# Layer 0's two left-over tokens of each pair of steps share one full expert gather, and GpSimd queues two weight slabs behind the last one

### What is the reference?

```python
for layer in range(2):                      # SEQ 256, D 1024, float32
    h = rms_norm(x, mix_norm[layer])
    x = x + (parallel_gmlp_mla(h, ...) if layer == 0 else conformer_conv(h, ...))   # causal conv, width 31
    h = rms_norm(x, ffn_norm[layer])
    x = x + peer_layer(h, w_q[layer], sub_keys[layer], expert_u[layer], expert_v[layer])

def peer_layer(h, w_q, sub_keys, expert_u, expert_v):   # 8 heads, 16 of 16384 experts per head and token
    q = (h @ w_q).reshape(T, 8, 2, 128)
    s = einsum('thcd,chnd->thcn', q, sub_keys)
    top_s, top_i = top_k(s, 16)                         # then the best 16 of the 16 x 16 sums
    idx, gate = best 16 experts, softmax of their sums
    act = gelu(einsum('thkd,td->thk', expert_u[idx], h))
    return einsum('thk,thkd->td', gate * act, expert_v[idx])
```

### Which lines change?

In layer 0 the 2 left-over tokens of an even step have their 64 rows in the lower half of the partitions and those of the odd step behind it in the upper half of one gather of 128 rows, at the end of the odd step: 15 gathers in an even step and 16 in an odd one, all full, 62 in the layer. Indices and gates of the left-over tokens are therefore copied by ScalarE into a column that both steps share, and the tokens' slots 62 and 63 are filled with tokens 60 and 61 once more, so that the upper half finds them. The scratch for splitting h moves with the numbering of the buffers. SyncE no longer loads slabs 8 and 9 of pw1: GpSimd queues both as one DMA (1 MB) behind layer 0's last gather, and SyncE's wait stands ahead of slab 10; the formula of the gather waited for is the same (second from the end), which is now a full gather with a full one behind it.

```diff
-GATHERS = [-(-n // PER_GATHER) for n in TOKENS]
+FULL = [n // PER_GATHER for n in TOKENS]
+PAIRED = TOKENS[0] % PER_GATHER
+PAIR_AT = TOKENS[0] - PAIRED
+POOL_SLABS = 2
+def last_two(layer, step):
+    return layer == 0 and step % 2 == 1
 def begun(layer, step):
-    return layer * STEPS * GATHERS[0] + step * GATHERS[layer]
+    return layer * (STEPS * FULL[0] + STEPS // 2) + step * FULL[layer] + (step // 2 if layer == 0 else 0)
+        def by_pool(n):
+            return 0 <= n - first["pw1"] - PW1_EARLY < POOL_SLABS
         def gathers(layer, step):
-            return [(begun(layer, step) + q, q) for q in range(GATHERS[layer])]
+            return [(begun(layer, step) + q, q) for q in range(FULL[layer] + last_two(layer, step))]
 # SyncE
-                if n == first["pw1"] + PW1_EARLY:
+                if n == first["pw1"] + PW1_EARLY + POOL_SLABS:
                     g = begun(1, 0) - 2
                     sp.wait_ge(S(f"uv_landed{g % UV}"), 16 * (g // UV + 1))
...
+                if by_pool(n):
+                    continue
 # GpSimd
-            pool.tensor_copy(x_win[:, :, :], x_all[:, :, 0:SLOT]).then_inc(S("x_kept"), 1)
+            pool.tensor_copy(x_win[:, :, 0:WIN], x_all[:, :, 0:WIN])
+            pool.tensor_copy(x_win[:, :, WIN:SLOT], x_all[:, :, PAIR_AT:WIN]).then_inc(S("x_kept"), 1)
-                        r = gather_rows(layer, q)
-                        pool.indirect_dma_start(uv[n % UV][0:r, :], None, t[f"uv{layer}"],
-                                                bass.IndirectOffsetOnAxis(ap=idx[0:r, sg, q:q + 1], axis=0)
+                        pool.indirect_dma_start(uv[n % UV][:, :], None, t[f"uv{layer}"],
+                                                bass.IndirectOffsetOnAxis(ap=idx[:, sg, q:q + 1], axis=0)
                                                 ).then_inc(S(f"uv_landed{n % UV}"), 16)
...
+                if layer == 0:
+                    n = first["pw1"] + PW1_EARLY
+                    pool.wait_ge(S("slab_used"), n + POOL_SLABS - RING)
+                    at = n % RING
+                    pool.dma_start(ring[:, at:at + POOL_SLABS, :], t["pw1"][PW1_EARLY:PW1_EARLY + POOL_SLABS].rearrange("k p c -> p k c")
+                                   ).then_inc(S("slabs_pooled"), 16)
 # ScalarE
+            def by_column(to, of, step, ready):
+                sg, n = STEPS * layer + step, FULL[layer]
+                if layer == 0:
+                    half = slice(0, P // 2) if step % 2 == 0 else slice(P // 2, P)
+                    both = sg + 1 - step % 2
+                    act.activation(to[half, both, n:n + 1], of[half, n:n + 1], ACT.Copy)
+                act.activation(to[:, sg, 0:n], of[:, 0:n], ACT.Copy).then_inc(ready, 1)
```

More of the change, by code:

```diff
@@ L158, in build @@
         ident = sb("ident", [P, P])
+        ident_twice = sb("ident_twice", [P, P])
         ones = sb("ones", [P, P])
@@ L266, in build @@
         y_tok = part(BLOCK)
-        h_three = shaped(uv[H_AT][:, 0:2 * KC * PARTS * STACK], (2, KC, PARTS * STACK))
-        rest = [uv[REST_AT][0:PARTS * STACK, i * D:(i + 1) * D] for i in range(2)]
+        h_three = [shaped(uv[(begun(layer, 0) + H_AT) % UV][:, 0:2 * KC * PARTS * STACK], (2, KC, PARTS * STACK)) for layer in range(2)]
+        rest = [[uv[(begun(layer, 0) + REST_AT) % UV][0:PARTS * STACK, i * D:(i + 1) * D] for i in range(2)] for layer in range(2)]
         part = carve(scratch, 2832)
@@ L325, in last_of @@
             return n
-        def gather_rows(layer, q):
-            return TOPK * SIDE * (min(TOKENS[layer], PER_GATHER * (q + 1)) - PER_GATHER * q)
+        def by_pool(n):
+            return 0 <= n - first["pw1"] - PW1_EARLY < POOL_SLABS
         def gathers(layer, step):
-            return [(begun(layer, step) + q, q) for q in range(GATHERS[layer])]
+            return [(begun(layer, step) + q, q) for q in range(FULL[layer] + last_two(layer, step))]
         def block_end(name, b):
@@ L426, in _ @@
                                pattern=[[-1, P]], channel_multiplier=1).then_inc(S("c_ident"), 1)
+            pool.wait_ge(S("c_ident"), 1)
+            of, to = (v.rearrange("p (t k) -> p t k", k=SLOT) for v in (ident, ident_twice))
+            pool.tensor_copy(to[:, :, 0:WIN], of[:, :, 0:WIN])
+            pool.tensor_copy(to[:, :, WIN:SLOT], of[:, :, PAIR_AT:WIN]).then_inc(S("c_ident"), 1)
             for k in range(HALF):
@@ L490, in _ @@
                                 pool.wait_ge(S("wv_ready"), begun(before // STEPS, before % STEPS))
[L491 to L494, removed]
+                            n_full = FULL[layer]
+                            f = pool.tensor_tensor(gate_w[:, sg % 2, 0:n_full * COLS].rearrange("p (q k) -> p q k", k=COLS),
+                                                   gate_t[:, sg, 0:n_full].unsqueeze(2).broadcast_to([P, n_full, COLS]),
+                                                   tok_mask[0].unsqueeze(1).broadcast_to([P, n_full, COLS]), ALU.mult)
+                            if last_two(layer, step):
+                                f = pool.tensor_tensor(gate_w[:, sg % 2, n_full * COLS:], gate_t[:, sg, n_full:].broadcast_to([P, COLS]),
+                                                       tok_mask[1], ALU.mult)
+                            f.then_inc(S("gate_spread"), 1)
+                if layer == 0:
[4 more added lines that the diff above has]
+                                   ).then_inc(S("slabs_pooled"), 16)
         def slab_ready(pe, n):
-            pe.wait_ge(S(f"slab_landed{n % RING}"), 16 * (n // RING + 1))
+            if by_pool(n):
+                pe.wait_ge(S("slabs_pooled"), 16)
+            else:
+                pe.wait_ge(S(f"slab_landed{n % RING}"), 16 * sum(not by_pool(m) for m in range(n % RING, n + 1, RING)))
         def keep_warm(pe, n, where, cols=256):
@@ L547, in turn @@
                 cols = slice(c * P, (c + 1) * P)
-                a = pe.transpose(bank[6 + blk % 2][:, cols], block_out[:, blk % 2, cols], ident[:, :])
+                if name == "w_out":
+                    a = pe.matmul(bank[6 + blk % 2][:, cols], block_out[:, blk % 2, cols], ident_twice[:, :], start=True, stop=True)
+                else:
+                    a = pe.transpose(bank[6 + blk % 2][:, cols], block_out[:, blk % 2, cols], ident[:, :])
             a.then_inc(S("turned"), 1)
@@ L564, in stacks @@
                     for c in range(KC):
-                        a = pe.transpose(wide[i][0:PARTS * STACK, c * P:(c + 1) * P], h_three[:, i, c, :], ident[:, :])
+                        a = pe.transpose(wide[i][0:PARTS * STACK, c * P:(c + 1) * P], h_three[layer][:, i, c, :], ident[:, :])
                     a.then_inc(S("stacked"), 1)
@@ L843, in _ @@
             multiply(pe, "w_out", 0, cat, range(4, KC))
+            pe.wait_ge(S("c_ident"), 2)
             turn(pe, "w_out", 0)
@@ L923, in indices @@
                 act.wait_ge(S("idx_by_expert"), sg + 1)
-                act.activation(idx[:, sg, :], bank[3][:, 0:GROUPS], ACT.Copy).then_inc(S("idx_ready"), 1)
+                by_column(idx, bank[3][:, 0:GROUPS], step, S("idx_ready"))
             def gates(step):
@@ L928, in gates @@
                 act.wait_ge(S("gate_by_expert"), sg + 1)
-                act.activation(gate_t[:, sg, :], bank[3][:, GROUPS:2 * GROUPS], ACT.Copy).then_inc(S("gate_ready"), 1)
+                by_column(gate_t, bank[3][:, GROUPS:2 * GROUPS], step, S("gate_ready"))
             def split(i, n):
@@ L938, in split @@
                         act.wait_ge(S("stack_factor"), layer + 1)
-                    act.activation(rest[i][:, :], wide[i][0:rows, :], ACT.Copy, scale=stack_r[0:rows, i:i + 1])
+                    act.activation(rest[layer][i][:, :], wide[i][0:rows, :], ACT.Copy, scale=stack_r[0:rows, i:i + 1])
                     act.activation(stack[i][:, :], wide[i][0:rows, :], ACT.Copy, scale=stack_r[0:rows, i:i + 1]).then_inc(S("part0"), 1)
@@ L942, in split @@
                     act.wait_ge(S(f"rest{n - 1}"), 2 * layer + i + 1)
-                    act.activation(stack[i][0:rows, :], rest[i][0:rows, :], ACT.Copy).then_inc(S(f"part{n}"), 1)
+                    act.activation(stack[i][0:rows, :], rest[layer][i][0:rows, :], ACT.Copy).then_inc(S(f"part{n}"), 1)
             if layer:
@@ L959, in act_peer @@
             for i in range(2 - layer):
-                act.activation(h_three[:, i, :, :].rearrange("p c (m k) -> p c m k", k=STACK),
+                act.activation(h_three[layer][:, i, :, :].rearrange("p c (m k) -> p c m k", k=STACK),
                                h_win[:, :, i * STACK:(i + 1) * STACK].unsqueeze(2).broadcast_to([P, KC, PARTS, STACK]),
@@ L1287, in peer @@
                         dve.wait_ge(S(f"part{n}"), 2 * layer + i + 1)
-                        dve.tensor_tensor(rest[i][0:rows, :], rest[i][0:rows, :], stack[i][0:rows, :], ALU.subtract).then_inc(S(f"rest{n}"), 1)
```

(7 more changed lines are left out.)

### Where does the old version spend its time?

One profiled execution on the slowest core, in us unless ns is written; L12 is line 12 of the kernel. 1 busy time (PEld: TensorE's weight loads), 2 busy tenths in 40 slices (PEclk: granted clock), 3 DMA queues, 4 the chain that ended last, 5 costly groups with the idle time before them and its releaser, 6 DMA issues.

```text
span 472.2 us, 5864 instructions; the slowest of 8 cores (459.6 to 472.2 us)
## 1 busy us (share of the span) xinstructions
PE 364.5 (77%) x2051; PEld 132.7 (28%) x2051; DVE 252.4 (53%) x699; ACT 141.6 (30%) x383; POOL 116.0 (25%) x180
## 2 busy tenths in 40 slices
PE   6999798688796789767777786789967667676665
PEld 4433454443121112111111111258746311111100
DVE  1734642834944675347643433348548887663443
ACT  2154442652421141111411111153544424141111
POOL 2201000160333332323322321006502443323300
PEclk9999988868867655667675757789985775555555
DMA  7999999989999999999999999689998999999993
GB/s 196 321 328 329 333 325 322 313 238 319 337 326 285 322 325 330 276 325 339 330 334 282 314 341 334 158 242 305 347 335 309 318 328 346 339 342 337 340 329 165
DMA packets 27598, 145.96 MB, mean 309 GB/s; under 512 B 3248, under 2 KB 3632, under 8 KB 15408
## 3 DMA queue, kind: packets, MB, share of 16 engines
q0 software_dynamic: 13600, 98.57, 64.5%
q1 hardware_dynamic: 13824, 47.00, 30.6%
q10 hardware_dynamic: 144, 0.02, 0.0%
HBM read 145.44 MB, written 0.13 MB: 308 GB/s over the span
## 4 chain that ended last, share of the span: by engine, by line
DMA 47%; PE 25%; DVE 11%; issue 9%; ACT 5%; POOL 2%; SPq 0%; DVEq 0%; POOLq 0%; ACTq 0%
DMA sb_arena<-uv,sb_idx 45%; PE wide L525 8%; DVE sb_junk L1254 5%; PE bank L650 5%; DMA sb_ring<-w_in 2%; PE bank L706 2%; PE wide L633 1%; PE bank L708 1%; POOL sb_arena L482 1%; PE bank L723 1%; ACT sb_wv L1001 1%; PE wide L548 1%; PE bank L762 1%; PE wide L762 1%; ACT sb_acts L994 1%
## 5 line engine op out<-in xcount | busy, mean ns | idle before, releaser
L1254 DVE SCALAR_TENSOR_TENSOR sb_junk<-wide,sb_arena 128x1024 bf16<-128x1024 f32 x96 | 117.5, 1224 | 141.7 <-DMA sb_arena<-uv,sb_idx 98.3
L650 PE MATMUL bank<-sb_arena,sb_wv 128*64 128x512 f32 (+1 forms) x512 | 133.6, 743 | 74.6 <-ACT sb_wv L1001 74.1
L482 POOL DMA_INDIRECT sb_arena<-uv,sb_idx x96 | 92.6, 964 | 264.5 <-PE bank L650 179.9
L633 PE MATMUL wide<-sb_stack,sb_sel 96*128 96x512 bf16 x192 | 83.5, 532 | 0.0
L994 ACT ACTIVATE sb_acts<-sb_dots 128x1 f32<-128x1 f32 x96 | 19.6, 204 | 204.9 <-DVE sb_junk L1254 204.9
L650 PEld LDWEIGHTS bank<-sb_arena,sb_wv 128*64 128x64 f32 (+1 forms) x512 | 22.5, 155 | 144.0 <-ACT sb_wv L1001 140.2
L525 PE MATMUL wide<-sb_ring,sb_h_win 128*32 128x128 f32 (+2 forms) x640 | 47.5, 345 | 6.3 <-ACT sb_stack L940 4.7
L633 PEld LDWEIGHTS wide<-sb_stack,sb_sel 96*128 96x128 bf16 x192 | 12.5, 107 | 95.9 <-issue 81.1
L525 PEld LDWEIGHTS wide<-sb_ring,sb_h_win 128*64 128x64 f32 (+1 forms) x640 | 34.1, 146 | 15.5 <-ACT sb_stack L940 5.2
L1001 ACT ACTIVATE sb_wv<-sb_gate_w,sb_acts 128x4 f32<-128x4 f32 x96 | 28.7, 299 | 3.2
L373 POOL TENSOR_TENSOR sb_arena<-sb_arena,sb_consts 128x992 f32<-128x992 f32 x4 | 8.7, 2164 | 36.7 <-DVEq L1506 36.7
(11 more groups left out here) (257 smaller groups left out, 368.0 us busy)
## 6 DMA issues: line engine op xcount, KB each, us to landing
sb_ring<-w_q SPq DMA_DIRECT2D x32, 512.0 KB, 19.8
sb_ring<-pw SPq DMA_DIRECT2D x24, 512.0 KB, 15.9
sb_ring<-w_in SPq DMA_DIRECT2D x8, 512.0 KB, 16.4
sb_ring<-w_out SPq DMA_DIRECT2D x8, 512.0 KB, 19.6
sb_ring<-w_in SPq DMA_DIRECT2D x8, 336.0 KB, 8.8
sb_arena<-uv,sb_idx POOLq DMA_INDIRECT x96, 21.1
sb_ring<-mla_w_uq SPq DMA_DIRECT2D x3, 384.0 KB, 16.6
sb_ring<-mla_w_ukv SPq DMA_DIRECT2D x2, 512.0 KB, 18.3
```

Source lines behind the costliest of these rows:

```text
L482: pool.indirect_dma_start(uv[n % UV][0:r, :], None, t[f"uv{layer}"], bass.IndirectOffsetOnAxis(ap=idx[0:r, sg, q:q + 1], axis=0)).then_inc ...
L633: a = pe.matmul(wide[n % 2][:, cols], sel[:, col * P:(col + 1) * P], stack[which][:, cols], start=True, stop=True)
L650: a = pe.matmul(bank[0][tile * slots:(tile + 1) * slots, 0:width], wv[:, n % WV, at:at + slots], uv[n % UV][:, D + width * tile:D + width ...
L1254: dve.scalar_tensor_tensor(out=junk[:, :], in0=wide[n % 2][:, :], scalar=1.0, in1=uv[n % UV][:, 0:D], op0=ALU.mult, op1=ALU.mult, accum_ou ...
```

### What were the times without the change?

| | us |
|---|---|
| median of 3 runs (lowest to highest) | 469.02 (468.58 to 472.72) |
| the profiled execution, its own time | 473.99 |
| its span on the profiled core 1, the slowest | 472.2 |
| spans of the eight cores | 459.6 to 472.2 |
| TensorE busy in the span | 364.5 (77%) |
| VectorE busy | 252.4 (53%) |
| ScalarE busy | 141.6 (30%) |
| GpSimd busy | 116.0 (25%) |

### What was expected?

The prediction took layer 0's gathers to be bound by the DMA engines. Step ends were to give 4.5 to 6 us, plus 2, less 1.5: about 6 us, so 463.0 us, range 458.0 to 467.5.

### What happened to the run time?

New time over old: 0.9869, so faster.

| | before | after |
|---|---|---|
| median, 6 runs each (us) | 471.64 | 465.21 |
| lowest to highest | 468.58 to 473.45 | 464.90 to 466.54 |
| ratio, with its 95% interval | | 0.9869 (0.9834 to 0.9904) |
| spans of the cores in the profiled execution | 459.6 to 472.2 | 453.8 to 463.2 |

A second comparison on another chip gave 0.9892 (0.9863 to 0.9922), 460.36 against 465.55 us. In some executions the cores of one die ran at a lower clock and longer; the ratios leave these executions out, and where a trace is of such an execution, only the other die's cores are read.

A forecast was written before the change was run, and what follows sets the result against it.

The forecast's parts named there:

- A half gather takes the time of a full one: Layer 0's step ends: 12 us moved 0.53 MB, or 1.6 us, too little, so 64 rows take about a full gather's time.
- the rival, that the dips belong to the change of step: Layer 0's step ends: the dips stay, the last full gather competes with slabs and lands 3 us later, giving 472 us.
- 1.5 us at each of three step ends, and as much for the fourth: Layer 0's step ends: 4.5 us back from three, as much for the fourth if its tail share goes: 4.5 to 6.
- The two slabs fill a hole and are worth little: End of layer 0: GpSimd's two slabs fill 1 MB, 3 us, of a nearly idle 7 us; given little.
- Up to 2 us for the straggler: Layer 0's tail: up to 2 us may come if the straggling gather, a consequence of uneven halves, goes too.
- less 1 to 2 us for the last gather: End of layer 0: 1 to 2 us may be lost as a full last gather shares the engines with the slabs.
- less 0.4 us in ScalarE: ScalarE's added copies: 0.4 us may be lost.
- the convolution runs at TensorE's pace: Convolution after layer 0: TensorE sets its pace and layer 1's first gather waits for indices, so earlier slabs give little.

### Why was the prediction right, and which of its terms were not?

The time predicted was 463.0 us (458.0 to 467.5), 6 us less than the 469.02 known then; measured were 465.21 against 471.64, 6.4 us less, and 5.2 us less on a second chip. So the direction and the size held. The time itself came out 2.2 us above the forecast, as the kernel before took 471.64 us in six runs instead of the 469.02 of the three known then.

The main cause: layer 0 has 62 gathers in place of 64, and in this stage, bound by the DMA engines, a gather costs about 3.1 us whether it fetches 128 rows or 64 into partitions 0 to 63. The number that shows it: when the four gathers of 64 rows were made full in the kernel before, 2.1 MB more, the time stayed the same (ratio 1.0012, 0.9983 to 1.0040). With 62 gathers and all slabs left to SyncE the stage (layer 0's first dot product to its last) was 5.2 us shorter than with those 64 full ones (182.1 against 187.3 us, cores 4 to 7, one chip), and with the whole change 6.0 us shorter than before it, about two slots of 3.1 us.

- **A half gather takes the time of a full one.** The prediction read this from a dip: at a step end 12 us moved 0.53 MB too little. It held, and the cause is in part where the rows land; the rival, that the dips belong to the change of step, fell, as with four full gathers in place of the half ones the windows there moved 317, 324 and 340 GB/s. With the 64 rows issued as two gathers of 32, the kernel took 465.17 us when both landed in partitions 0 to 63 and 461.56 us when the second landed in 64 to 95. At its lowest, at the end of the second step before, 16 rows a microsecond started, each in transfer for up to 1.0 us, against some 40 rows of mostly 0.31 us in the steady part, with 16 engines busy in either. The Trainium skill, page "SBUF — State Buffer", section "Door 1: The DMA port swizzle", gives such a mechanism: partitions 0 to 63 reach only 8 of the 16 ports through which DMA writes. The trace agrees with it in that the rate falls, to 195 GB/s against 330 over 4 us; the ports themselves no run here shows. The same page of the Trainium skill, section "Can I just issue two DMAs to hit both halves?", says that two transfers can't be fused to use both halves. The measurement differs and decides here: two gathers of 32 rows in opposite halves got back about half of the loss, 3.6 us by the medians (3.1 by the ratios) of some 6, and the mean rate from 120 to 280 us rose from 332.9 to 336.7 GB/s, where full gathers had 339.8.
- **1.5 us at each of three step ends, and as much for the fourth.** This held in the sum: the stage of layer 0's gathers went from 189.5 to 183.5 us, at the upper end of 4.5 to 6. The mean DMA rate from 120 to 280 us, a stretch with three of the dips, rose from 328.3 to 335.5 GB/s, 2.1% of 160 us or 3.4 us, 1.1 us a dip. By steps the time didn't come four times 1.5 us, but as whole slots where a gather is gone: the first step took 41.7 us before and 39.0 after and the third 50.3 and 46.8, while the second (50.4 and 50.8) and the fourth (47.1 and 47.2) kept theirs.
- **The two slabs fill a hole and are worth little.** Right as far as the runs tell. In the traces before and after no engine waits for a slab in the convolution. The kernel before with the slabs alone had a ratio of 1.0029 (1.0002 to 1.0056), and the whole change (460.36 us, kernel before 465.55) was within 0.5 us of the pairing of gathers without the slabs (460.84, kernel before 465.35, on another chip). And the hole had little need of them. In the two windows of 4 us ahead of the last dot product the DMA engines moved 203 and 49 GB/s before, 337 and 262 with the four gathers full and no slab on GpSimd's queue, 233 and 250 with the slabs and the half gathers, and 335 and 323 with the whole change (medians of cores): the straggler and most of the hole went with the half gather. After the change the DMA engines run low ahead of layer 1's first gather (213 GB/s in that slice) for want of work, since its indices hang on TensorE, ScalarE and VectorE.
- **Up to 2 us for the straggler, less 1 to 2 us for the last gather, less 0.4 us in ScalarE.** These terms were mis-sized, and the sum took 1.5 us off where its own terms make 1.4 to 2.4. The last gather's dot product follows the one before it by 3.3 us with the whole change on one chip, and without GpSimd's slabs, on another, by 2.5 us with 64 full gathers and by 2.7 with the pairing (cores 4 to 7): that the slabs cost the last gather 0.6 to 0.8 us rather than 1 to 2 is likely, but no pair on one chip shows it. The tail gave nothing on top: from the first to the last dot product of the last step, 15 distances, it took 47.1 us before, with a half gather at the end, and 47.2 after, with a full one. Of ScalarE's added copies 0.05 us stand ahead of the first gather. What does stand there is a term that the sum had at nothing: the matmuls that fill the token slots 62 and 63 took 1.32 us where four transposes had taken 0.75. On the first chip the gathers began at 93.2 us before and 92.8 after, so nothing shows in the total; on the second they began at 92.8 us with the whole change and at 91.2 with the slabs added to the kernel before. 0.6 us of that are the matmuls, and the rest was not followed.
- **The step that failed: the convolution runs at TensorE's pace, with no cost of its own in the sum.** The stage took 54.2 us in place of 52.8, and so gave 1.4 us back; on another chip it took 54.0 us with 64 full gathers against 53.1 and 53.2 with each half gather as two of 32 rows, so 0.8 to 0.9 us went with a full last gather there and not with the pairing. Half of the 1.4 us is its start: from ScalarE's copy of layer 0's result to its copy of the first block it was 4.8 us on every core before, and 4.8 to 6.3 us after, median 5.5. The granted clock of these windows goes with it. Before, core 1 (busy of PE, PEld, DVE, ACT, POOL; clock, DMA share, GB/s):

```profile
308.00:312.00 4.00, 4.00 (x15) 1.94 (x14) 1.70 (x4) 2.37 (x6) 0.00 (x0) 0.81 0.85 171
312.00:316.00 4.00, 3.09 (x40) 2.46 (x42) 1.81 (x3) 1.20 (x3) 0.00 (x0) 1.00 0.99 327
```

After, core 7, and the first transposes of the stage there, which took 1.12 us; before they took 0.66:

```profile
296.00:300.00 4.00, 1.52 (x6) 0.20 (x4) 1.23 (x2) 1.86 (x4) 0.00 (x0) 0.87 1.00 338
300.00:304.00 4.00, 3.85 (x34) 3.03 (x34) 1.09 (x3) 1.33 (x3) 0.00 (x0) 0.70 0.99 329
```
```profile
301.09 1.12 PE L728 MATMUL bank<-sb_ident,sb_arena 128*128 128x128 f32 x4
```

Before, TensorE had the last half gather's work right behind the one before it and was busy all 4 us from 308 us on, and in the window of the transposes the clock was granted in full (1.00, 2.4 GHz). After, the last full gather's dot product comes 3.6 us behind the one before it, TensorE is busy 1.52 of 4 us, and the share granted falls to 0.87 and 0.70, towards the lower level of 1.2 GHz (0.50). The slow transposes go with a full last gather: they took 1.06 us or more on 22 of 28 cores of the four kernels that have one (of one of them only cores 4 to 7 count), on 6 of 32 cores of the four kernels whose layer ends with 64 rows, and 0.65 or 0.66 us on all others. In the changed kernel the one core with fast ones (core 5, clock 1.00 in every window from 290 to 302 us) kept the 4.8 us. That the wait is what lowers the clock was not tried by a run of its own. The other half of the 1.4 us is spread over the stage and was not followed.

So that the sum came out is partly luck: the 2 us for the tail didn't come, and the costs that it had at nothing, 0.6 us in the matmuls and up to 1.4 us in the convolution, stand against costs of the last gather and the copies that were smaller than forecast. And 1.3 us of the 6.4 lie ahead of layer 0's first dot product (111.5 us before, 110.2 after), where no run shows a cause.

What stays open: the whole change was at 0.9869 on one chip and 0.9892 on the other, the pairing of gathers without the slabs at 0.9937 (0.9901 to 0.9973). By the medians the slabs add 0.5 us to the pairing, by the ratios 2 us, with intervals that overlap, and by themselves they gained nothing; whether they help a little once the last gather is full is open. And why a dip is left when the 64 rows are spread over both halves is open.

### What carries over to other kernels?

In a stage bound by gathers, count the gathers and not the bytes: here a half-filled gather into the lower half of the partitions cost about a full slot of 3.1 us, so left-over rows are worth packing into full gathers. A step of the DMA rate at the same place of every step, with the engines shown busy, is the sign of it. A hole in the DMA at one place is worth filling only if something later waits for the bytes; with the slabs alone the engines ran low 50 us later (131 GB/s in the 4 us ahead of layer 1's first gather, medians of cores, against 342 before), and the time didn't fall. And a change of layout has a price where its indices or tokens are made: look there for instructions that doubled.

### What did the runs show of the hardware that was not expected?

A gather of 64 rows into partitions 0 to 63 took as long as one of 128 rows into all: with four half gathers the kernel took 465.35 us, with four full ones in their place 465.22, on one chip. The same 64 rows, issued as two gathers of 32, were faster by 3.6 us when the second went to partitions 64 to 95 (461.56 us) than when it went to 32 to 63 (465.17 us). In the slow stretch all 16 DMA engines count as busy (share 0.98 to 1.05) at 176 to 260 GB/s, so the busy share alone doesn't show it.
